# Routed experts with 64-token windows, and a gated delta recurrence on 64-column matrices

### Which function is being tuned?

```python
def gated_delta_chunked(q, k, v, g, beta, s0):   # CHUNK = 64, 4 heads of 128, two directions, 2 x 256 tokens
    ...
    gc = jnp.cumsum(g, axis=-1)
    decay = jnp.where(incl, jnp.exp(jnp.where(incl, gc[..., :, None] - gc[..., None, :], 0.0)), 0.0)
    k_beta = k * beta[..., None]
    lower = jnp.where(strict, jnp.einsum('...id,...jd->...ij', k_beta, k) * decay, 0.0)
    a_mat = jnp.eye(CHUNK, dtype=jnp.float32) + lower
    rhs = jnp.concatenate([v * beta[..., None], k_beta * jnp.exp(gc)[..., None]], axis=-1)
    sol = lax.linalg.triangular_solve(a_mat, rhs, left_side=True, lower=True, unit_diagonal=True)
    u, w = sol[..., :dv], sol[..., dv:]
    ...
    def step(s, inp):
        u_c, w_c, qk_c, qd_c, kd_c, ge_c = inp
        v_new = u_c - jnp.einsum('...ck,...kv->...cv', w_c, s)
        o_c = jnp.einsum('...ck,...kv->...cv', qd_c, s) + jnp.einsum('...ij,...jv->...iv', qk_c, v_new)
        s = s * ge_c[..., None, None] + jnp.einsum('...ck,...cv->...kv', kd_c, v_new)
        return s, o_c

def hier_moe(h, ...):   # top-1 of 4 groups, then top-2 of its 8 experts; combine is 0 for all other experts
    ...
    for grp in range(N_GROUPS):
        hid = jax.nn.silu(jnp.einsum('td,edf->tef', t, w_gate[grp])) * jnp.einsum('td,edf->tef', t, w_up[grp])
        out = out + jnp.einsum('tef,efd->td', hid * combine[:, grp, :, None], w_down[grp])
```

### What was edited?

Delta recurrence: the chains by head and the transition matrices go. `inverse(n)` works on one unit, which is one tile of 128 tokens for each direction, with 4 heads, 2 chunks and 2 directions as 16 matrices of 64 by 64 in one tensor. Four units are inverted in two streams of two. `recur(n, d)` then moves the state of direction `d` through the two chunks of the unit, by a correction of the values and a product with the keys, and starts as soon as unit `n` is ready. GpSimd multiplies the state by its decay.

Experts: the tokens are sorted by expert with one-hot matmuls, and each expert works on a window of 64 sorted tokens, two experts to a pair. A pair's tokens are the stationary operand, one expert on each half of the array's columns, and the weights are the moving one. Besides the 16 pairs there are four spare pairs for experts with more than 64 tokens, whose weights are fetched by indirect DMAs with row numbers computed on the chip; a spare that isn't taken has row numbers out of bounds. A last matmul for each pair spreads the outputs to their tokens with the routing weights. The weights of a pair are three slabs of 2 MB, in seven slots, the last four of which are first filled ahead of the stage that merges the branches.

```diff
-    out += [4 * KD * P, 4 * KD * P, 2 * 2 * D] * (N_EXP // 2)
...
+            pair_windows = [2 * i for i in range(N_EXP // 2)]
+            for at, w in ((3, 32), (8, 34), (13, 36), (18, 38)):
+                pair_windows.insert(at, w)
+            npairs = len(pair_windows)
...
+                        if g % 3 < 2:
+                            e = w + g % 3
+                            SP.dma_start(slot, experts_in[P * e:P * e + P, :]).then_inc(full, 16)
+                        else:
+                            SP.dma_start(slot.rearrange("p (a b) -> p a b", a=2),
+                                         experts_out[P * w:P * w + 2 * P, :].rearrange("(a p) b -> p a b", a=2))\
+                                .then_inc(full, 16)
...
+                elif POOL:
+                    POOL.wait_ge(done[mark[0]], mark[1])
+                    at = w - N_EXP
+                    if g % 3 < 2:
+                        row_ = bass.IndirectOffsetOnAxis(ap=rows_i[:, at + g % 3:at + g % 3 + 1], axis=0)
+                        POOL.indirect_dma_start(out=slot, out_offset=None, in_=experts_in, in_offset=row_,
+                                                bounds_check=N_EXP * P - 1, oob_is_err=False).then_inc(full, 16)
...
+            def in_chunks(o, A, B):
+                for q in range(RH):
+                    for c_ in range(2):
+                        last = mm(o[half[c_], q, :], A[half[c_], q, :], B[half[c_], q, :], start=True, stop=True)
+                return last
...
+            def inverse(n):
+                late = n >= 2
+                A, B = [bank[2 * (n % 2) + i].rearrange("p (q n) -> p q n", n=CH) for i in range(2)]
+                X, Mt, Xt, Y, EB, E = [rooms[n][:, i, :, :] for i in range(6)]
+                units = [(4 * d + h, d, h, tile_of(n, d)) for d in range(2) for h in range(4)]
+                def rows():
+                    for q, d, h, T in units:
+                        for o, src in ((A, gcr), (B, btr)):
+                            for c_ in range(2):
+                                last = mm(o[half[c_], q, :], ident[0:4, h:h + 1].to_broadcast([4, CH]),
+                                          src[0:4, d, tokens(T, c_)], start=True, stop=True)
                     return last
-
-                for seq in range(2):
-                    for step in range(2):
-                        for d in range(2):
-                            T = 2 * seq + (step if d == 0 else 1 - step)
-                            tk = slice(P * T, P * T + P)
-                            beta, egc, ken = [a[:, hh] for a in (bt[:, T, 4 * d:4 * d + 4], gl[:, T, d, :], kend[:, T, d, :])]
-                            st = st2[:, d, hh, :]
-                            first = 0 if d == 0 else 1
-
-                            def turned():
-
-                                each(0, lambda o, i: mm(o, ident[0:4, hs[i]:hs[i] + 1].to_broadcast([4, P]), gcr[0:4, d, tk],
-                                                        start=True, stop=True))
-                                each(1, lambda o, i: nc.tensor.transpose(o, cv[:, 4 + hs[i], tk], ident))
-                                each(2, lambda o, i: nc.tensor.transpose(o, cv[:, 8 + hs[i], tk], ident))
-                                return each(3, lambda o, i: nc.tensor.transpose(o, cv[:, hs[i], tk], ident))
-                            S.step("pe", turned)
-
-                            def decay():
-                                for i in range(n):
-                                    r_, g_ = S.slot(0)[:, i, :], gcc[:, T, d, hs[i]:hs[i] + 1]
-                                    nc.vector.scalar_tensor_tensor(Dh[:, i, :], r_, g_, k2c(f"nstrict{d}"), ALU.subtract, ALU.mult)
-                                    last = nc.vector.scalar_tensor_tensor(DTh[:, i, :], r_, g_, k2c(f"inclT{d}"),
-                                                                          ALU.subtract, ALU.mult)
-                                return last
-                            S.step("dve", decay)
-
-                            def exps2():
-                                nc.scalar.activation(Dh, Dh, ACT_F.Exp)
-                                return nc.scalar.activation(DTh, DTh, ACT_F.Exp)
-                            S.step("act", exps2)
-
-                            def prep():
-                                link(nc.vector.tensor_copy(kt_, S.slot(1)))
-                                tt(rhsh[:, :, 1, :], S.slot(2), wide(beta), ALU.mult)
-                                tt(qeh, S.slot(3), wide(egc), ALU.mult)
-                                link(tt(kbh, kt_, wide(beta), ALU.mult))
-                                tt(kdh, kt_, wide(ken), ALU.mult)
-                                return tt(rhsh[:, :, 0, :], kbh, wide(egc), ALU.mult)
-                            S.step("dve", prep, alone=False)
-                            yield
-
-                            def turned2():
-                                each(4, lambda o, i: nc.tensor.transpose(o, kbh[:, i, :], ident))
-                                return each(5, lambda o, i: nc.tensor.transpose(o, qeh[:, i, :], ident))
-                            S.step("pe", turned2)
-
-                            def keep2():
-                                nc.scalar.activation(kbTh, S.slot(4), ACT_F.Copy)
-                                return nc.scalar.activation(qeTh, S.slot(5), ACT_F.Copy)
-                            S.step("act", keep2)
-                            yield
-
-                            def products3():
-                                each(0, lambda o, i: mm(o, kbTh[:, i, :], cv[:, 4 + hs[i], tk], start=True, stop=True))
-                                each(1, lambda o, i: mm(o, cv[:, 4 + hs[i], tk], kbTh[:, i, :], start=True, stop=True))
-                                return each(2, lambda o, i: mm(o, cv[:, 4 + hs[i], tk], cv[:, hs[i], tk], start=True, stop=True))
-                            S.step("pe", products3)
-
-                            def masks2():
-                                tt(Mh, S.slot(0), Dh, ALU.mult)
-                                tt(Mth, S.slot(1), DTh, ALU.mult)
-                                link(tt(QKh, S.slot(2), DTh, ALU.mult))
-                                tt(Mh, Mh, alln(k2c(f"nstrict{d}")), ALU.mult)
-                                tt(Mth, Mth, alln(k2c(f"strictT{d}")), ALU.mult)
-                                link(tt(QKh, QKh, alln(k2c(f"inclT{d}")), ALU.mult))
-                                tt(Mh, alln(ident), Mh, ALU.subtract)
-                                link(tt(Mth, Mth, alln(ident), ALU.add))
-                                tt(Xth, Mth, alln(k2c(f"level{1 - d}")), ALU.mult)
-                                return tt(Mh, Mh, alln(k2c(f"level{d}")), ALU.mult)
-                            S.step("dve", masks2)
-                            yield
-                            yield from invert(S, d, Mh, Mth, Xth, Yh)
-                            two_wide = S.slot(0, wide=2).rearrange("p a (w c) -> p a w c", w=2)
-
-                            def solve():
-                                for i in range(n):
-                                    last = mm(two_wide[:, i, :, :].rearrange("p a b -> p (a b)"), Xth[:, i, :],
-                                              rhsh[:, i, :, :].rearrange("p a b -> p (a b)"), start=True, stop=True)
-                                return last
-                            S.step("pe", solve)
-                            S.step("act", lambda: nc.scalar.activation(uwh, two_wide, ACT_F.Copy))
-                            yield
-
-                            last_slot = 2 if n == 1 else 3
-
-                            def parts_products():
-                                for cc_ in range(2):
-                                    ck = slice(CH * cc_, CH * cc_ + CH)
-                                    each(S.far * cc_, lambda o, i: mm(o, uwh[ck, i, 0, :], kdh[ck, i, :], start=True, stop=True))
-                                    each(S.far * cc_ + 1, lambda o, i: mm(o, kdh[ck, i, :], uwh[ck, i, 1, :],
-                                                                          start=True, stop=True))
-                                return each(last_slot, lambda o, i: mm(o, uwh[:, i, 0, :], QKh[:, i, :], start=True, stop=True))
-                            S.step("pe", parts_products)
-
-                            def parts():
-                                tt(Qth, qeTh, S.slot(last_slot), ALU.subtract)
-                                for cc_ in range(2):
-                                    for i in range(n):
-                                        ge = gend[:, (2 * T + d) * 2 + cc_, hs[i]:hs[i] + 1]
-                                        nc.vector.scalar_tensor_tensor(Ph[:, cc_, hs[i], :], ident, ge,
-                                                                       S.slot(S.far * cc_)[:, i, :], ALU.mult, ALU.subtract)
```

(304 more changed lines are left out.)

476 lines of the change are left out of this document (307 added, 169 removed).

### What does the profiler show before the change?

The page is one execution under the profiler, slowest core; times in us unless marked ns, Lnnn a source line. Parts: engine busy times, 40 slices in busy tenths (PEclk is TensorE's granted clock), DMA queues, the critical chain, the costliest instruction groups (busy, mean ns, idle before and its releaser), DMA issues. The chain is left out here.

```text
span 3411.1 us, 39655 instructions
## 1 busy us (share of the span) xinstructions
PE 2860.6 (84%) x16722; PEld 1999.3 (59%) x16722; DVE 1065.6 (31%) x2737; ACT 493.8 (14%) x1118; POOL 51.2 (1%) x43
## 2 busy tenths in 40 slices
PE   4987899989688997695888584778878699999997
PEld 2465668435564873343778342666653477777775
DVE  0036323000552220124453335777741300000001
ACT  1012212000221210103332011211110100000000
POOL 0010000001000000001110000000000000000000
PEclk9976899999759999896888795777878699999999
DMA  4331233333213334110000110000002134433342
GB/s 159 134 149 50 99 123 148 136 136 149 111 50 124 124 148 170 58 74 26 3 3 4 58 65 29 1 1 1 1 25 100 74 126 158 161 148 148 148 154 80
DMA packets 25600, 311.77 MB, mean 91 GB/s; under 512 B 2634, under 2 KB 5074, under 8 KB 6610
## 3 DMA queue, kind: packets, MB, share of 16 engines
q1 hardware_dynamic: 25426, 309.24, 23.8%
HBM read 306.07 MB, written 3.16 MB: 91 GB/s over the span
## 5 line engine op out<-in xcount | busy, mean ns | idle before, releaser
L448 PE MATMUL pair<-weight_ring,arena 128*128 128x512 f32 (+5 forms) x1616 | 650.3, 564 | 42.1 <-DVE arena L998 15.1
L448 PEld LDWEIGHTS pair<-weight_ring,arena 128*128 128x128 f32 x1616 | 303.6, 194 | 384.6 <-issue 358.7
L2070 PE MATMUL pair<-arena,weight_ring 128*128 128x256 f32 x2048 | 447.2, 380 | 1.0 <-ACT arena L334 1.0
L2070 PEld LDWEIGHTS pair<-arena,weight_ring 128*128 128x128 f32 x2048 | 390.8, 191 | 61.7 <-issue 7.2
L883 PE MATMUL pair<-arena,weight_ring 128*128 128x256 f32 x1408 | 304.4, 379 | 2.1 <-issue 1.1
L883 PEld LDWEIGHTS pair<-arena,weight_ring 128*128 128x128 f32 x1408 | 267.4, 190 | 39.1 <-issue 1.5
L401 PE MATMUL pair<-constants,arena 128*128 128x128 f32 (+1 forms) x324 | 62.6, 376 | 190.9 <-DVE arena L384 73.9
L2104 PE MATMUL pair<-weight_ring,arena 128*128 128x512 f32 x512 | 222.3, 592 | 0.0
L2090 DVE TENSOR_TENSOR arena<-pair,arena 128x512 f32<-128x512 f32 x32 | 22.1, 692 | 608.9 <-PE pair L2070 608.9
L401 PEld LDWEIGHTS pair<-constants,arena 128*128 128x128 f32 (+1 forms) x324 | 56.8, 197 | 202.4 <-issue 199.5
L336 DVE COPY arena<-pair 128x512 f32<-128x512 f32 (+4 forms) x51 | 32.8, 644 | 453.5 <-PE pair L448 402.5
(11 more groups left out here) (371 smaller groups left out, 3033.3 us busy)
## 6 DMA issues: line engine op xcount, KB each, us to landing
weight_ring<-stream SPq DMA_DIRECT2D x133, 2048.0 KB, 7.3
weight_ring<-stream SPq DMA_DIRECT2D x4, 1024.0 KB, 4.8
arena<-rows_in SPq DMA_DIRECT2D x1, 3264.0 KB
weight_ring<-stream SPq DMA_DIRECT2D x2, 1152.0 KB, 5.1
arena<-bias_rows SPq DMA_DIRECT2D x2, 1024.0 KB
arena<-rows_in SPq DMA_DIRECT2D x2, 1024.0 KB
u_rest<-arena SPq DMA_DIRECT2D x1, 2048.0 KB, 6.3
arena<-u_rest SPq DMA_DIRECT2D x1, 2048.0 KB
```

Of the source, the lines that this page charges most:

```text
L448: last = nc.tensor.matmul(bank[b][:, 0:nn], left(k, m), w[:, k * n + h0:k * n + h0 + nn], start=(j == 0), stop=(j == kt - 1))
L2070: last = mm(bank[b][:, t * S:(t + 1) * S], w[:, ((2 * j + t) * KD + k) * P:((2 * j + t) * KD + k + 1) * P], tT[:, k, :], start=(k == 0), s ...
```

### How long did it take before?

| | |
|---|---|
| median of 3 executions | 3418.12 us (3412.36 to 3419.12) |
| the profiled execution | 3412.88 us, span 3411.1 us |
| TensorE busy (PE) | 2860.6 us, 84% |
| VectorE busy (DVE) | 1065.6 us, 31% |
| ScalarE busy (ACT) | 493.8 us, 14% |
| GpSimd busy (POOL) | 51.2 us, 1% |
| DMA, mean | 311.77 MB, 91 GB/s |

### What was predicted before the run?

It took the experts as bound by TensorE and the delta recurrence by TensorE and VectorE waiting on each other. 3418 - 270 (delta) - 345 (experts) + 10 (sorting) = 2813 us; it predicted 2820 us, range 2740 to 2960.

### Did it help?

The edit saved 18.0% of the run time.

The changed kernel took 2801.11 us (median of 4 executions, 2800.62 to 2801.63) against 3415.66 us before: a ratio of 0.8201, with a 95% interval of 0.8187 to 0.8215. That is 614.6 us less, 19 us from the 2820 us of the prediction and inside its range.

What follows compares the result with a forecast made beforehand.

Steps and rivals of the forecast that it cites:

- The main cause: the experts: Experts' stage: 670 us, bound by TensorE, falls to 320 us for 20 pairs as column halves overlap; saves 345 us.
- the case without overlap: Experts' stage: if the two column halves don't overlap, the experts take 500 us and the whole kernel about 2995 us.
- the pair: Experts' stage: a pair takes 6.9 + 3.5 + 3.5 us, with transposes and bubbles 16 us.
- Loads: Experts' stage: loads remain 100.7 MB, taking 245 us at 410 GB/s, with seven slots filled early.
- The delta recurrence: Delta stage: 404 us falls to 135 us, from half of a similar recurrence's 320 us and smaller preparation; removes about 270 us.
- states beneath the inversions: Delta stage: states of the first units run beneath the second inversions; no size of its own within the 270 us.
- three reasons for the gain: Delta stage: half the level-product entries, all heads of both directions inverted in one step, first units' states beneath second inversions.
- The products of the doubling levels: Delta stage: 1,792 level-product entries, half of 3,584 at 32 ns each, take 57 us.
- Sorting: Token sorting, against the removed spreading of weights, costs about 10 us more.
- The sum: Whole kernel: 3418 - 270 - 345 + 10 = 2813 us.

### Why was the prediction right, and which of its steps were off?

- **The main cause: the experts.** Of the 612 us by which the span is shorter, 379.5 are in the experts' stage. The prediction took the dense experts' stage, 670 us, to be bound by TensorE, and the new one too, with 20 pairs of 16 us, a gain of 345 us. The stage fell to 290.5 us, a gain of 379.5 us, with TensorE busy 286 us and one wait of 1.5 us for weights. Two causes share it about equally. With both experts' tokens on the whole width of the array, so that nothing overlaps, the stage took 487.5 us and the kernel 2997.3 us: 182.5 us come from streaming fewer columns, since only windows of tokens are multiplied (the combining products and the spare pairs, which the old stage did not have, are already paid from this), and 197 us from the two column halves running at once. The prediction drew the overlap from products on four quadrants of the array in the trace before, 24 ns for 64 columns where 54 would be the cost alone; that inference held, and so did its price for the case without overlap, about 2995 us.
- **A term that was mis-sized: the pair.** 16 us were allowed where 14.27 were measured. The products (6.98 us for the inputs, 3.48 for the outputs, 3.53 for the combining) are those of the sum; transposes and changes of tile shape add only 0.3 us, not the 2 us allowed. 20 x 1.7 us is the 35 us by which this gain was forecast too small. (670 - 320 us would be 350; the prediction has 345 without a reason, and the stage has just 5 us beyond its 20 pairs, 290.5 - 285.4.)
- **Loads.** That 100.7 MB would stay beneath the products at 410 GB/s was right: 420 GB/s in a steady pair. But there was little in reserve, and the spare pairs, which move next to no data and hold no token with these inputs, gave the loads time to catch up. With these four pairs left out the stage fell by 47.5 us and not by 4 x 14.27 = 57.1: a pair then took 14.83 us, which is 6.29 MB at the 425 GB/s that DMA moved, so the loads set the pace.
- **The delta recurrence.** The prediction was 135 us and a gain of about 270. The stage fell from 392 to 148 us, 244 us, and begins 8 us later, mainly because of more preparation, so 236 us net: 34 us too much was promised. The prediction halved the 320 us of the RWKV recurrence, another stage on 64-column matrices, and took off 25 us more for a smaller preparation; 13 of these did not come (148 us instead of 135). The 8 us were not in the sum, and the rest is that it counted the stage as 404 us, of which 12 us lie around the recurrence and stay. With the old recurrence put back alone the kernel took 3045.4 us, 244 us more.
- **A step that failed: states beneath the inversions.** That the states of the first units run beneath the inversions of the later ones was one of the prediction's three reasons for the gain. With the states moved behind all inversions the kernel took 2803.0 us, 1.9 us more, which is within the noise. The gain is in TensorE's work and in how well it is fed: busy time fell from 315 to 133 us, and idle time from 77 to 15 us. Some of the busy time is the clock's: with the inversions in one stream, at a granted clock of 0.77 (before: 0.79), the new recurrence's entries took 166 us and not 133. VectorE's busy time in the stage fell too, from 286 to 70 us, and no run separates the smaller products from the fewer VectorE operations between them. The products of the doubling levels alone went from 177.6 us (896 entries of 128 columns on the whole array) to 56.2 us (1,792 entries of 64 columns, 31 ns each; 57 us had been forecast). The second stream is what keeps TensorE fed: in one stream the kernel took 2862.2 us, 61 us more: 28 us of it idle time, and 33 us of longer busy time at a lower granted clock (0.77 against 0.92).
- **Sorting.** 10 us more were forecast. The stretch with the sorting went from 213 to 211.5 us, and the tail from 14 to 19 us, so 3.5 us more.
- **The sum.** The parts add up to 2813 us, and the 2820 us of the forecast add 7 us without a reason. The gain of the experts was forecast 35 us too small, that of the delta recurrence 34 us too large, and the sorting 6 us too dear, so the total came out well in part by luck, as two errors cancelled. In the spans 612 us went, of 605 in the sum.

### What carries over to other kernels?

Where the stationary operand has only 64 columns, put two independent products on the two column halves and issue them in alternation: here that halved the price of these products (20.6 to 10.5 us of a pair), and issuing long runs for one half first lost half of the gain. After such a change look at the loads again: with the spare pairs left out they set the pace (14.83 us a pair against 14.27). And count what padding costs, since four empty spare pairs take 49 us here. For a chain of short products, measure busy time before giving credit to overlap: a second stream was worth 61 us where TensorE had gaps, and moving further work beneath it was worth nothing once TensorE was busy nine tenths of the time.

### What did the runs show of the hardware that was not expected?

- TensorE starts a matmul on an idle column half ahead of three entries that stand before it and wait for the other half (2519.42 against 2519.85 to 2520.71 us, with the experts of a pair issued one after the other). The Trainium skill's page "TensorE: Matmul & The Clock Gate", section "The mechanism" of its part on packing, says that matmuls start and end in program order. The recorded starts here do not, across halves, and the time agrees with them: 12.17 us for inputs that take 13.73 us when nothing overlaps. The measurement decides.
- A change between column halves and the whole array costs very little: a pair with halves takes 14.27 us, and 24.25 - 13.73 / 2 - 6.87 / 2 = 13.95 us would be the price with ideal halves, so the changes of shape cost at most some 0.3 us a pair together. The Trainium skill's page "TensorEngine Tiling (Array Packing)", section "Key Properties", says that changing the tiling mode drains TensorE; the 0.3 us leave room for that, but no run here shows a drain by itself.
- DMA kept up 420 GB/s through a steady pair while TensorE was busy all the time at a granted clock of 1.00, and 404 to 446 GB/s in slices of 6 us for 190 us without the spare pairs. The Trainium skill's page "DMA: Bandwidth & Descriptors", section "Specifications", has 435 GB/s as the ceiling of the fabric; the means of these stretches, 420 and 425 GB/s, stay below it, though single slices read up to 446.
- Gaps cost twice here: the same 3,024 entries of the delta stage took 133 us of TensorE at a granted clock of 0.92 with two streams and 166 us at 0.77 with one, beside 28 us more idle time.
